# Delta rule on eight cores: where a prefix tile's A0 is transposed in TensorE's queue

## What was changed

An odd tile of the prefix has its A0 transposed in `st` 2, no longer in `st` 3. In every prefix tile the transposes now stand behind the convolution of that step (and behind the columns, where the step has them), ahead of the projection; own tiles keep their place. VectorE's copy to B0 follows the same `flip_step`, in its own queue at the place of `pre`.

```diff
                 def flip_step(n):
-                    return 2 if own(n) else 3
+                    return 3 if n % 2 == 0 and not own(n) else 2
...
                             heads(b6, lambda h: K[:, h, tsl], lambda h: K[:, h, tsl]).then_inc(s_pK, 1)
-                        if st == flip_step(n):
-                            e.wait_ge(s_A0, n + 1)
-                            bt = b6[:].bitcast(BF16)
-                            for h in range(4):
-                                m = e.transpose(out=bt[:, h * 128:(h + 1) * 128], in_=A0t[n // 2 % 2][:, 4 * (n % 2) + h, :], identity=ident_bf[:])
-                            m.then_inc(s_pT, 1)
+
+                    def flip(n):
+                        e.wait_ge(s_A0, n + 1)
+                        bt = b6[:].bitcast(BF16)
+                        for h in range(4):
+                            m = e.transpose(out=bt[:, h * 128:(h + 1) * 128], in_=A0t[n // 2 % 2][:, 4 * (n % 2) + h, :], identity=ident_bf[:])
+                        m.then_inc(s_pT, 1)
...
                             if 0 <= hs - 5 < T:
                                 pre(hs - 5, st)
+                                if own(hs - 5) and st == flip_step(hs - 5):
+                                    flip(hs - 5)
...
                             if a in CONV:
                                 convolve(CONV[a])
+                            if 0 <= hs - 5 < T and st == flip_step(hs - 5) and not own(hs - 5):
+                                flip(hs - 5)
                             if a in PROJ:
                                 project(*PROJ[a])
```

## The program it belongs to

```python
p   = rms_norm(h) @ W_in                      # q, k, v of both mixers, gate, decay, beta
dqkv = causal_short_conv(dqkv)               # 4 taps, then SiLU
a_strict = where(strict, (k_beta @ k.T) * l_mask, 0)     # 64 x 64 per chunk and head
t_mat = a_strict + eye
value       = triangular_solve(t_mat, v_beta)
k_cumdecay  = triangular_solve(t_mat, k_beta * exp(decay))
def step(S, inp):                            # over the chunks
    v_new = val - kc @ S
    o = qd @ S + att @ v_new
    return S * cd + kt.T @ v_new, o
h = h + concat[rms_norm(attention), rms_norm(o) * silu(gate)] @ W_out
h = h + relu(rms_norm(h) @ W1)**2 @ W2
```

## Where the time went without the edit

| | before |
|---|---|
| time, median of 3 (lowest to highest) | 1620.03 us (1619.64 to 1624.62) |
| the profiled execution, its time | 1624.52 us |
| the same, span of the slowest core (core 1) | 1623.1 us |
| spans of cores 0 to 3 | 1505.5, 1623.1, 1606.8, 1619.8 us |
| spans of cores 4 to 7 | 1513.8, 1611.9, 1612.7, 1621.5 us |
| core 1, busy TensorE / VectorE / ScalarE / GpSimd | 1410.0 / 613.9 / 762.1 / 694.3 us |
| core 1, 110 to 310 us, busy TensorE / VectorE / ScalarE / GpSimd | 182.44 / 129.14 / 122.75 / 121.28 us |

### Profiler output for the unedited kernel

The page is one execution under the profiler, slowest core; times in us unless marked ns, Lnnn a source line. Parts: engine busy times, 40 slices in busy tenths (PEclk is TensorE's granted clock), DMA queues, the critical chain, the costliest instruction groups (busy, mean ns, idle before and its releaser), DMA issues. The chain is left out here.

```text
span 1623.1 us, 40586 instructions; the slowest of 8 cores (1505.5 to 1623.1 us)
## 1 busy us (share of the span) xinstructions
PE 1410.0 (87%) x14576; PEld 849.8 (52%) x14576; DVE 613.9 (38%) x1151; ACT 762.1 (47%) x1521; POOL 694.3 (43%) x967
## 2 busy tenths in 40 slices
PE   0589999999999999649888888738999999999997
PEld 0245555555555655523444444317775676577563
DVE  1337666565667777753333333432001000100100
ACT  2445666655666566655546455505422342233210
POOL 2654666465565644348334321104542342244230
PEclk9998999999999999759999999968999999999999
DMA  7733332232221101236343544474022012012101
GB/s 213 232 106 108 103 119 82 78 106 58 88 67 54 55 27 55 79 92 189 122 144 104 180 128 162 143 252 165 26 79 74 19 66 78 19 61 79 53 14 67
DMA packets 51858, 160.21 MB, mean 99 GB/s; under 512 B 5824, under 2 KB 6080, under 8 KB 50112
## 3 DMA queue, kind: packets, MB, share of 16 engines
q1 hardware_dynamic: 51648, 157.46, 30.0%
HBM read 132.27 MB, written 25.17 MB: 97 GB/s over the span
## 5 line engine op out<-in xcount | busy, mean ns | idle before, releaser
L1841 POOL TENSOR_TENSOR aT<-rz 128x256 bf16<-128x256 f32 x288 | 177.5, 618 | 310.0 <-ACT rz L1787 309.5
L579 PE MATMUL ps<-uA,WW 128*128 128x512 bf16 x800 | 199.8, 388 | 19.7 <-ACT WW L689 19.7
L1787 ACT ACTIVATE rz<-ps 128x256 f32<-128x256 f32 x288 | 110.5, 385 | 183.2 <-PE ps L1728 177.6
L1728 PE MATMUL ps<-nT,W1a 128*128 128x256 bf16 x1728 | 191.9, 274 | 1.3 <-ACT nT L1775 1.3
L1728 PEld LDWEIGHTS ps<-nT,W1a 128*128 128x128 bf16 x1728 | 169.7, 98 | 23.5 <-issue 1.7
L579 PEld LDWEIGHTS ps<-uA,WW 128*128 128x128 bf16 x800 | 78.3, 100 | 112.4 <-issue 29.7
L1494 ACT ACTIVATE PT<-ps 128x512 bf16<-128x512 f32 x160 | 86.6, 594 | 86.5 <-PE ps L1407 86.5
L593 PE MATMUL ps<-prw,dgw 128*128 128x512 bf16 x400 | 107.4, 392 | 13.3 <-ACT prw L739 12.3
L1832 DVE TENSOR_TENSOR hr<-ps,hr 128x512 f32<-128x512 f32 x36 | 24.9, 692 | 226.3 <-PE ps L1743 226.3
L748 ACT ACTIVATE thb<-ps 128x512 f32<-128x512 f32 x118 | 70.3, 596 | 81.5 <-PE ps L593 81.4
L1378 PE MATMUL ps<-uA,WW 128*128 128x512 bf16 x352 | 86.5, 391 | 23.6 <-PEq L154 7.9
(11 more groups left out here) (259 smaller groups left out, 2990.8 us busy)
## 6 DMA issues: line engine op xcount, KB each, us to landing
stgA<-w_ff SPq DMA_DIRECT2D x55, 512.0 KB, 5.0
xTq<-xsT SPq DMA_DIRECT2D x38, 512.0 KB, 4.1
xtok<-xs SPq DMA_DIRECT2D x32, 512.0 KB, 3.8
xres<-xs SPq DMA_DIRECT2D x18, 512.0 KB, 4.8
out<-xres SPq DMA_DIRECT2D x18, 512.0 KB, 5.5
hn<-out SPq DMA_DIRECT2D x18, 512.0 KB, 5.1
hr<-out SPq DMA_DIRECT2D x18, 512.0 KB, 4.1
out<-hr SPq DMA_DIRECT2D x18, 512.0 KB, 2.7
```

Source lines behind the costliest of these rows:

```text
L579: m = e.matmul(bank[:, 0:512], lhsT=Wc(kt, c0, c0 + 128), rhs=U[:, kt, :], start=(kt == 0), stop=(kt == 7))
L1728: m = e.matmul(ps[z % 4][:, 0:SBT], lhsT=W1c(kt, ft), rhs=nT[ob % 2][:, kt, :], start=(kt == 0), stop=(kt == 7))
L1787: e.activation(out=rz[z % 2][:], in_=ps[z % 4][:, 0:SBT], func=AF.Relu).then_inc(s_rz, 1)
L1841: e.tensor_tensor(out=aT[ob % 2][:, ft, :], in0=rz[z % 2][:], in1=rz[z % 2][:], op=ALU.mult).then_inc(s_aT, 1)
```

## Forecast, written ahead of the run

The prediction took TensorE's in-order queue to bound the prefix. B0 waits return as prw waits, net zero, except about 1 us from the first: 0 to 1 us of 1620, hence 1619.5 us, 8 in 10 between 1615 and 1624.

## On the chip

About level: a run takes 0.36% more time than it did.

The changed kernel takes 1628.34 us (median of 20 executions; the kernel before 1622.19 us, median of 20). The ratio is 1.0036, with a 95% interval of 1.0026 to 1.0046: slower by 4 to 7.5 us. Executions in which the cores of a die ran at a lower clock, two of the changed kernel among them, are in the medians and not in the ratio. The forecast was no change, 1619.5 us in a range up to 1624.

The account below looks back on a forecast made before the run.

Parts of the forecast that it names:

- The B0 wait goes: TensorE in a column step's pair, core 1: the 1.38 us wait for VectorE's B0 copy disappears with the change.
- It comes back at the convolution: Next convolution after the B0 wait: TensorE arrives 1.38 us earlier and waits about 1.7 us for prw, not 0.30 us.
- the pair on core 1 that the prediction priced at net zero: The one pair shown, with columns, convolution at 227.06 us: 1.38 us B0 wait removed, then waited for prw instead.
- Nothing of this chain is moved: Chain to the prw copy starts at the convolution ahead of the moved transposes, so prw comes no earlier; net zero.
- Pairs without a B0 wait gain nothing: Prefix pairs where TensorE does not wait for B0: the change wins 0 us there.
- the moved transposes stand at nothing in the sum: Four odd-tile transposes (0.40 us) move behind the convolution; no work is removed and the sum of 0 to 1 us charges nothing.
- The first wait of 2.8 us may leave 1 us: First B0 wait on core 1, 2.8 us: removing it may win about 1 us.
- The way to slower named Pm: Moved transposes delay Pm 0.40 us in most prefix pairs; core 3 at most some 10 us, about 1627 us; slower 0.10.
- Core 1 as the slowest core: Profile from 110 to 310 us: core 1 was taken as slowest, with 6.9 us of first-level B0 waits.
- 6.9 us won on core 1 alone: Faster rival: the prw wait dissolves too, all 6.9 us come back, 1613 us; faster by over 0.3% had 0.17.

## Review

### Why the prediction was wrong

The prediction said: the wait for B0 goes, the whole of it comes back at the next convolution as a wait for prw, and the time stays. It had 73% on a change within 0.3%, and a range up to 1624 us. The kernel became slower by 0.36% (1.0026 to 1.0046), from 1622.19 to 1628.34 us. Some 2 us of the distance to the forecast of 1619.5 us lie in its base, which was a median of three executions, 1620.03 us.

The main cause is that taking the wait for B0 away won nothing, since the same convolution then waited for prw instead, while moving the transposes added costs at the start and the end of the prefix that the prediction had put at nothing. The largest are a collision of VectorE with GpSimd (8.10 to 8.73 us in the first column step, 7.94 to 8.62 us in a later one) and transposes that no longer filled a wait of TensorE (87.1 to 87.4 us became 88.1 to 88.3 us in the last stretch).

- **The B0 wait goes: right.** On core 3, from 160 to 690 us, 15.5 us of waits for B0 fell to nothing.
- **It comes back at the convolution: right, and too small.** The wait for prw grew from 5.5 to 23.1 us there. In the middle of the prefix of core 3 the step took 7.56 us before and after, as forecast. In the pair on core 1 that the prediction priced at net zero the wait grew from 0.30 to 2.31 us, where 1.7 us was forecast, and the step took 8.17 us in place of 7.67 us, both at the full clock. That the copy to prw held the step was shown from the other side too: with that copy put ahead of the softplus work in the kernel before, the waits for B0 stayed (15.4 us) and the time still fell to 0.9956 (0.9934 to 0.9978).
- **"Nothing of this chain is moved": this step failed.** The chain is the convolution, tanh on ScalarE, the softplus inputs nz and zp on VectorE, a table load of 1.28 us and the prw copy. No instruction of it was moved, but one of its instructions was delayed by another engine's. With B0 early, GpSimd starts its sums without the gap that it had, and in the first column step of core 3 nz, which waits while GpSimd works on SBUF, took 2.98 us in place of 2.36 us. The step grew from 8.10 to 8.73 us. With GpSimd's sums held back until zp was made, it was 8.10 us again. On cores 3 and 7 this happens twice, 1.3 us in all. In the priced pair on core 1 it was zp, 0.69 us in place of 0.17 us. The Trainium skill states the rule in "SBUF — State Buffer", section "Who interferes with whom": a VectorE instruction with two SBUF inputs contends with a GpSimd instruction that reads SBUF, and the shared ports are an exclusive lock. By that rule nz, whose two inputs are both zz, waits for the whole of the GpSimd instruction that came ahead of it; the trace agrees, with 2.36 us where 0.19 us is normal. In the changed kernel nz also waited through the second GpSimd instruction, which started 2.27 us after it (2.98 us).
- **Pairs without a B0 wait gain nothing, and the moved transposes stand at nothing in the sum: half right.** In the middle of the prefix eight intervals sum to 50.1 to 50.5 us before and 50.3 to 50.5 us after; one of them grew by 0.09 us in every block, and one interval of block 9 shrank by 0.7 to 1.0 us, which nobody had forecast. But the prediction read one pair and took it for the whole prefix, the end included. This step failed too. Where the own blocks begin, every step has a convolution, TensorE waits about 0.3 us for prw ahead of it, and the transposes had passed in or beside such waits. Behind the convolution they push the projection back, and with it the next prw: 3.75 us from one convolution to the next became 3.98 us. Over the 17 intervals there it is 0.7 to 1.2 us on cores 3 and 7. With the last six prefix tiles transposed ahead of the convolution, 88.1 to 88.3 us became 87.4 us.
- **The first wait of 2.8 us may leave 1 us: wrong sign.** It turned into one wait of 4.4 us at the convolution, and the step on core 1 grew from 8.09 to 8.72 us.
- **The way to slower named Pm: wrong path.** Waits for Pm on core 1 from 110 to 310 us were 1.6 us before and 1.9 us after. The side was the one that happened, its mechanism was not. Its sum is off as well: half of 10 us on top of 1619.8 us is about 1625 us, not 1627 us.
- **Core 1 as the slowest core: true of one execution.** Over 23 executions of the kernel before, core 3 or 7 was the slowest in 21 and core 1 in one. So 6.9 us won on core 1 alone would not have given 1613 us.

With the change in the middle of the prefix alone the kernel took 1.0009 of the time before (0.9995 to 1.0023), with the change in the first four and the last six prefix tiles alone 1.0026 (1.0011 to 1.0040), and with both 1.0036. The edges are shown to cost; for the middle a cost of up to 3.7 us is not excluded, and the mean spans of cores 3 and 7 grew by 3.1 and 3.7 us with it.

What the intervals account for on cores 3 and 7 is 1.3 us of collisions and about 1 us at the end of the prefix. In the middle some 0.9 us more and 0.7 to 1.0 us less nearly cancel. The third block adds 0.5 to 0.8 us in the executions in which a race between two engines falls the slower way. That makes 2 to 3 us, and the mean spans grew by 6.4 and 6.9 us. Some of the rest goes with the clock: the mean granted clock of the two cores fell by 0.0014 and 0.0030, and among 23 executions of the kernel before a clock lower by 0.001 goes with 1.0 us more, which makes 1.4 and 3.1 us. Why the clock is a little lower was not settled, and on core 3 the fall is little more than its standard error, 0.0010. It fell with the middle alone by 0.0018 and 0.0022 and with the edges alone by 0.0025 and 0.0017, so neither part can be named as its source. One to three us stay unexplained.

What the gain would have needed was tried in part. With prw copied ahead of the softplus work on ScalarE and the transposes moved, neither a B0 nor a prw wait is left in the column step: it takes 5.70 us, against 6.95 us with the same order on ScalarE and the transposes in their old place. But the next interval is 8.80 us against 7.47 us. The two executions took 1618.2 and 1619.5 us, more than the six with the old place (1613.1 to 1617.0 us).

### What to carry to other kernels

The wait with the largest total need not be the one that holds the loop: leaving 15.4 us of it in place and shortening the chain beside it won 0.4%. When a wait is taken away, ask where its time goes until every chain that closes the loop has been followed, and follow it in each regime of the loop, the start and the end of the stretch as well as one step of its middle. Work that fills a wait is free (four transposes, 0.22 us in each step in which they no longer did): before moving it behind the instruction that waits, look whether the engine then pays for it. An engine that gets its input earlier also starts earlier, and if its instructions hold up those of an engine on the critical chain, as GpSimd's did here, that alone can cost more than the earlier input wins.

### What the runs showed of the hardware

- A VectorE instruction on 128 x 32 elements with both inputs in SBUF took 0.19 us alone and 0.9 to 3.01 us beside GpSimd instructions that read SBUF; 2.98 us is one of 2.34 us and one of 0.66 us, back to back. A one-input instruction of that size (zp) took 0.17 us alone and 0.69 us beside a GpSimd instruction of 0.67 us.
- A race between two engines decided 0.8 us. In the third block GpSimd's halo copy comes up 0.03 to 0.07 us behind the first of two weight conversions on VectorE. Where the copy was held for 0.46 to 0.48 us, the second conversion took 0.48 us and the interval 6.35 to 6.42 us (cores 2, 5 and 6 before). Where the copy got through in 0.19 us, the second conversion took 1.25 us and the interval 7.15 to 7.18 us (cores 1, 2, 3, 5 and 7 after). In the kernel with the change in the middle only, whose code is the same up to that interval, both values occur (6.36 us on core 2, 7.14 us on core 5), so the kernel before can fall either way. With the first tiles changed all 14 intervals at the full clock, in four kernels, went the slower way, so the change seems to favour it; why is not shown.
- A half-speed stretch of the clock followed the idle time at the first column step on cores 1 to 3 and 5 to 7 of both kernels. Core 3, from that convolution to the one behind the next, before (the column after the engines is the granted clock, 1.00 for 2.4 GHz):

```profile
112.20:120.30 8.10, 5.26 (x61) 2.72 (x58) 3.71 (x7) 4.19 (x9) 6.87 (x8) 0.88 0.66 213
120.30:127.70 7.40, 7.09 (x116) 4.68 (x117) 2.48 (x4) 5.60 (x7) 4.45 (x7) 0.90 0.24 77
```

After:

```profile
111.90:120.70 8.80, 4.43 (x62) 2.40 (x60) 4.43 (x7) 4.26 (x9) 6.89 (x8) 1.00 0.61 186
120.70:128.60 7.90, 7.90 (x117) 5.05 (x118) 2.62 (x4) 5.64 (x7) 4.38 (x7) 0.78 0.25 67
```

Before, part of the half-speed stretch (1.2 GHz) fell in the interval in which TensorE waits anyway. After, all of it fell in the interval of work, which took 7.9 us and not 7.4 us. This differs from execution to execution and is not shown to come from the change: on core 7 before, the interval of work had a clock of 0.68 and took 9.03 us, and with the change 0.78 and 7.91 us.
